# Another order of the work in the first and the last tile, and the output bias added by GpSimd instead of by TensorE

### What does this kernel compute?

```python
def reference(x, c, w_ada, b_ada, w_in, b_in, w_pool, b_pool, ls_pool, w_dw, b_dw,
              ln_conv_g, ln_conv_b, w_pw, b_pw, w_out, b_out, ln_post_g, ln_post_b):
    # x (4, 8192, 1024) f32; u_a, z_a, each half of glu_b, z_b: 512 wide; alpha = 2 ** 0.25
    mod = jax.nn.silu(c) @ w_ada + b_ada
    shift, scale, gate = jnp.split(mod, 3, axis=-1)
    h = layer_norm(x) * (1.0 + scale[:, None, :]) + shift[:, None, :]
    proj = h @ w_in + b_in
    u_a, z_a, glu_b, z_b = proj[..., :o1], proj[..., o1:o2], proj[..., o2:o3], proj[..., o3:]
    pooled = causal_multiscale_pool(u_a)      # trailing means over 2, 4, 8, 16 tokens, minus the token
    y_a = jnp.einsum("bsgc,gcd->bsgd", pooled, w_pool) + b_pool
    y_a = y_a.reshape(y_a.shape[0], y_a.shape[1], D_POOL) * ls_pool * jax.nn.silu(z_a)
    v = glu_b[..., :D_CONV] * jax.nn.sigmoid(glu_b[..., D_CONV:])
    v = causal_depthwise_conv(v, w_dw, b_dw)  # 31 taps
    v = jax.nn.silu(layer_norm(v) * ln_conv_g + ln_conv_b)
    y_b = (v @ w_pw + b_pw) * jax.nn.silu(z_b)
    y = jnp.concatenate([y_a, y_b], axis=-1) @ w_out + b_out
    return layer_norm(DEEPNORM_ALPHA * x + gate[:, None, :] * y) * ln_post_g + ln_post_b
```

### What was edited?

The bias `gate * b_out / ALPHA` is made once as a bf16 tile `gbt` of 128 rows, and GpSimd adds it to each 128x1024 tile of x (`bias`) before VectorE's residual multiplies that by `ALPHA`; the 64 matmuls by `bprow` are gone. In the first tile the statistics' arithmetic comes before three of the four pooled groups, ScalarE writes two parts of the second tile's `hT` ahead of the square root `std_c(0)` and takes one small square root earlier, nine matmuls that overwrite an unused bank stand ahead of the first projection, and GpSimd takes the statistics of two x tiles before it issues three weight loads. In the last tile four output groups of the tile before, with their residuals, come before `stats` and the z projections, and the square root comes before the z evictions. At the end VectorE applies the last gain and bias to two blocks of 128 rows (`NL + 2`, `NL + 3`) in place of one. The bank order follows (`pf_groups`, left out below, as are the declarations).

```diff
@@ -331,7 +333,7 @@
             e.dma_start(out=gate, in_=rows[0:1, :].broadcast_to([128, D])).then_inc(S["d_brow"], 16)
-            e.dma_start(out=boutst[0:1, :], in_=rows[1:2, :]).then_inc(S["d_bout"], 16)
+            e.dma_start(out=boutst, in_=rows[1:2, :].broadcast_to([128, D])).then_inc(S["d_bout"], 16)
             for n in range(9, 12):
@@ -364,17 +366,16 @@
             store(4 * b + 3)
-            for s in range(2):
-                store(NL + s)
-            n = NL + 3
-            for h in range(2):
-                e.wait_ge(S["affd"], h + 1)
-                e.dma_start(out=y[n * 128:(n + 1) * 128, h * 512:(h + 1) * 512],
-                            in_=fb(n)[:, h * 512:(h + 1) * 512]).then_inc(S["d_stl"], 16)
-            store(NL + 2)
+            store(NL)
+            store(NL + 1)
+            for n in (NL + 2, NL + 3):
+                for h in range(2):
+                    e.wait_ge(S["affd"], 2 * (n - NL - 2) + h + 1)
+                    e.dma_start(out=y[n * 128:(n + 1) * 128, h * 512:(h + 1) * 512],
+                                in_=fb(n)[:, h * 512:(h + 1) * 512]).then_inc(S["d_stl"], 16)
             for r in range(NF):
                 e.wait_ge(S["d_st%d" % r], 16 * (NT - 1))
-            e.wait_ge(S["d_stl"], 80)
+            e.wait_ge(S["d_stl"], 96)
@@ -471,15 +472,13 @@
                         e.wait_ge(S["foldp"], 4)
-                        e.wait_ge(S["bprow"], 2)
                 bk = take("op", b, i)
...
                            else ybk(b)[:, kc - 4, s * 128:(s + 1) * 128])
-                    e.matmul(bk[:], lhsT=lhs, rhs=wout[:, kc, h * 512:(h + 1) * 512],
-                             start=(kc == 0), stop=False)
-                e.matmul(bk[:], lhsT=onesbf[:], rhs=bprow[:, h * 512:(h + 1) * 512],
-                         start=False, stop=True).then_inc(S["op"], 1)
+                    ins = e.matmul(bk[:], lhsT=lhs, rhs=wout[:, kc, h * 512:(h + 1) * 512],
+                                   start=(kc == 0), stop=(kc == 7))
+                ins.then_inc(S["op"], 1)
@@ -511,6 +510,11 @@
             ins.then_inc(S["mod"], 1)
+
+            wide = onesbf[:].unsqueeze(1).broadcast_to([128, 4, 128])
+            for n in range(9):
+                e.matmul(bank("sig", 0, 0)[:].rearrange("p (a b) -> p a b", b=128), lhsT=ident[:], rhs=wide,
+                         start=True, stop=True)
@@ -551,19 +555,22 @@
                     conv(k, i)
-                mid = 4 if 1 < k < NT - 1 else 0
+                mid = 4 if k > 1 else 0
                 for i in range(mid):
                     out_proj(b, i)
+                if k == NT - 1:
+                    stats(k)
                 for j in range(4):
                     in_proj("za", k, j, 4 + j)
-                stats(k)
+                if k < NT - 1:
+                    stats(k)
                 for j in range(4):
...
                 else:
-                    for i in range(6):
+                    for i in range(4, 6):
                         out_proj(b, i)
@@ -716,14 +723,19 @@
                 za_out(0, j)
-            for i in range(4):
-                square(0, i)
+            square(0, 0)
+            square(0, 1)
             norm_x(7)
+            square(0, 2)
+            square(0, 3)
             norm_x(8)
...
             zb_out(0, 1)
+            e.activation(out=sqt[:], in_=epst[:], func=AF.Sqrt).then_inc(S["sqt"], 1)
+            h_out(1, 0)
+            h_out(1, 1)
             std_c(0)
-            for c in range(8):
+            for c in range(2, 8):
                 h_out(1, c)
@@ -751,16 +763,19 @@
                     square(k, i)
+                if not more:
+                    std_c(k)
                 for j in range(4):
...
                 zb_out(k, 0)
-                std_c(k)
+                if more:
+                    std_c(k)
                 for j in range(1, 4):
                     zb_out(k, j)
-                mid = 1 < k < NT - 1
+                mid = k > 1
                 if mid:
@@ -772,10 +787,11 @@
             final(4 * b + 3)
-            for n in range(NL, NL + 3):
+            for n in range(NL, NL + 2):
                 std_f(n)
...
                 final(n)
+            std_f(NL + 2)
             std_f(NL + 3)
@@ -898,10 +914,7 @@
                 e.wait_ge(S["op"], 8 * b + i + 1)
-                if n < NL:
-                    e.wait_ge(S["d_f%d" % r], 16 * (n // NF + 1))
-                else:
-                    e.wait_ge(S["d_fl%d" % (n - NL)], 16)
+                e.wait_ge(S["f_b"], n + 1)
                 half = fb(n)[:, h * 512:(h + 1) * 512]
@@ -994,14 +1007,15 @@
             stats_x(7)
+            conv_out(0, 0)
+            conv_out(0, 1)
             stats_x(8)
-            for i in range(4):
-                conv_out(0, i)
+            conv_out(0, 2)
+            conv_out(0, 3)
             pooled_out(0, 0)
-            pooled_out(0, 1)
-            pooled_out(0, 2)
             conv_norm(0)
-            pooled_out(0, 3)
+            for g in range(1, 4):
+                pooled_out(0, g)
@@ -1027,15 +1041,13 @@
                     e.wait_ge(S["d_bout"], 16)
-                    e.memset(bprow[:], 0.0).then_inc(S["bprow"], 1)
-                    e.wait_ge(S["bprow"], 1)
-                    e.tensor_tensor(out=bprow[0:1, :], in0=gate[0:1, :], in1=boutst[0:1, :],
-                                    op=ALU.mult).then_inc(S["bprow"], 1)
+                    e.scalar_tensor_tensor(out=gbt[:], in0=gate, scalar=1.0 / ALPHA, in1=boutst,
+                                           op0=ALU.mult, op1=ALU.mult).then_inc(S["gbt"], 1)
                     e.wait_ge(S["d_wout"], 16 * 8)
...
                                                in1=gate, op0=ALU.mult, op1=ALU.mult).then_inc(S["fold"], 1)
-                mid = 4 if 1 < k < NT - 1 else 0
+                mid = 4 if k > 1 else 0
                 for i in range(4):
@@ -1062,22 +1074,24 @@
-                    n = NL + 3
-                    r = n % NF
-                    recip_f(n)
                     e.wait_ge(S["d_gpb"], 16)
-                    for h in range(2):
-                        half = fb(n)[:, h * 512:(h + 1) * 512]
-                        e.scalar_tensor_tensor(out=half, in0=half, scalar=fmv[r][:, 0:1],
-                                               in1=gpbt[:, h * 512:(h + 1) * 512],
-                                               op0=ALU.subtract, op1=ALU.mult).then_inc(S["f_t"], 1)
-                    e.wait_ge(S["f_rs"], 4)
-                    for h in range(2):
-                        half = fb(n)[:, h * 512:(h + 1) * 512]
-                        e.wait_ge(S["f_t"], h + 1)
-                        e.scalar_tensor_tensor(out=half, in0=half, scalar=frs[r][:],
-                                               in1=gpbt[:, D + h * 512:D + (h + 1) * 512],
-                                               op0=ALU.mult, op1=ALU.add).then_inc(S["affd"], 1)
+                    for n in (NL + 2, NL + 3):
+                        r = n % NF
+                        if n == NL + 3:
+                            recip_f(n)
+                        e.wait_ge(S["f_mv"], n + 1)
+                        for h in range(2):
+                            half = fb(n)[:, h * 512:(h + 1) * 512]
+                            e.scalar_tensor_tensor(out=half, in0=half, scalar=fmv[r][:, 0:1],
+                                                   in1=gpbt[:, h * 512:(h + 1) * 512],
+                                                   op0=ALU.subtract, op1=ALU.mult).then_inc(S["f_t"], 1)
+                        e.wait_ge(S["f_rs"], n - NL + 1)
+                        for h in range(2):
+                            half = fb(n)[:, h * 512:(h + 1) * 512]
+                            e.wait_ge(S["f_t"], 2 * (n - NL - 2) + h + 1)
+                            e.scalar_tensor_tensor(out=half, in0=half, scalar=frs[r][:],
+                                                   in1=gpbt[:, D + h * 512:D + (h + 1) * 512],
+                                                   op0=ALU.mult, op1=ALU.add).then_inc(S["affd"], 1)
@@ -1149,6 +1163,15 @@
                                 op=ALU.add).then_inc(S["aff"], 1)
+
+            def bias(n):
+                if n == 0:
+                    e.wait_ge(S["gbt"], 1)
+                if n < NL:
+                    e.wait_ge(S["d_f%d" % (n % NF)], 16 * (n // NF + 1))
+                else:
+                    e.wait_ge(S["d_fl%d" % (n - NL)], 16)
+                e.tensor_tensor(out=fb(n), in0=fb(n), in1=gbt[:], op=ALU.add).then_inc(S["f_b"], 1)
@@ -1173,14 +1196,15 @@
                 load_win(g)
+            e.wait_ge(S["init"], 4)
+            rs_x(5)
+            rs_x(6)
             e.dma_start(out=wpw[:], in_=w_pw.rearrange("(k p) n -> p k n", p=128)).then_inc(S["d_wpw"], 16)
...
                         ).then_inc(S["d_wg"], 16)
-
-            e.wait_ge(S["init"], 4)
-            for n in range(5, 9):
-                rs_x(n)
+            rs_x(7)
+            rs_x(8)
```

(48 more changed lines are left out.)

### What does the profiler show before the change?

One profiled execution on the slowest core, in us unless ns is written; L12 is line 12 of the kernel. 1 busy time (PEld: TensorE's weight loads), 2 busy tenths in 40 slices (PEclk: granted clock), 3 DMA queues, 4 the chain that ended last, 5 costly groups with the idle time before them and its releaser, 6 DMA issues.

```text
span 590.7 us, 12719 instructions; the slowest of 8 cores (586.5 to 590.7 us)
## 1 busy us (share of the span) xinstructions
PE 514.8 (87%) x4121; PEld 268.4 (45%) x4121; DVE 372.1 (63%) x548; ACT 297.2 (50%) x396; POOL 347.9 (59%) x363
## 2 busy tenths in 40 slices
PE   0047987798999999999999999999999999999970
PEld 0043564245544465446544654465446454564430
DVE  2669424858379745865576558665766573548867
ACT  2343143662836347644666556744774386154350
POOL 8000015555866856785478547864787369555796
PEclk9999989698999989999999999999999999999995
DMA  8999999479931478338823692249325812582123
GB/s 158 193 167 158 191 226 198 81 101 232 214 85 51 114 183 206 74 92 179 233 47 109 185 234 39 108 141 231 95 80 147 209 22 86 123 274 37 43 101 142
DMA packets 68033, 82.51 MB, mean 140 GB/s; under 512 B 29921, under 2 KB 52065, under 8 KB 67842
## 3 DMA queue, kind: packets, MB, share of 16 engines
q1 hardware_dynamic: 58082, 66.03, 43.0%
q0 software_dynamic: 9888, 15.66, 17.7%
HBM read 64.57 MB, written 16.78 MB: 138 GB/s over the span
## 4 chain that ended last, share of the span: by engine, by line
PE 62%; DMA 11%; POOL 8%; DVE 7%; issue 5%; SPq 3%; ACT 2%; DVEq 1%; ACTq 0%; POOLq 0%
PE pF L410 33%; PE pF L479 15%; PE pF L432 5%; DMA xin<-x 4%; PE pF L455 4%; DMA wout<-w_out 3%; SPq L312 2%; DMA ubuf<-wtab 2%; POOL wout L1216 2%; PE pF L481 2%; DMA arena<-arena 2%; DVE arena L887 2%; POOL scr L1121 1%; DVE arena L893 1%; POOL scr L1125 1%
## 5 line engine op out<-in xcount | busy, mean ns | idle before, releaser
L410 PE MATMUL pF<-hT,win 128*128 128x512 bf16 x1280 | 287.4, 383 | 12.6 <-ACT hT L609 7.0
L410 PEld LDWEIGHTS pF<-hT,win 128*128 128x128 bf16 x1280 | 125.2, 98 | 165.0 <-issue 20.3
L479 PE MATMUL pF<-wout,arena 128*128 128x512 bf16 x448 | 105.8, 379 | 0.0
L1121 POOL TENSOR_TENSOR scr<-ubuf 128x527 f32<-128x527 f32 x32 | 34.1, 1064 | 84.0 <-DVE arena L862 76.8
L1148 POOL TENSOR_TENSOR fball<-fball,gpbt 128x1024 f32<-128x1024 f32 x28 | 66.0, 2356 | 4.2 <-ACT fball L660 4.0
L1150 POOL TENSOR_TENSOR fball<-fball,gpbt 128x1024 f32<-128x1024 f32 x28 | 65.9, 2354 | 4.0
L479 PEld LDWEIGHTS pF<-wout,arena 128*128 128x128 bf16 x448 | 43.5, 98 | 51.7
L822 DVE SCALAR_TENSOR_TENSOR vsrc<-pF,colt,arena 128x512 bf16<-128x512 f32 x32 | 36.0, 1139 | 35.1 <-PE pF L410 25.4
L660 ACT ACTIVATE fball<-fball,fstat 128x1024 f32<-128x1024 f32 x28 | 34.4, 1238 | 40.6 <-POOL fstat L1110 40.6
L589 ACT ACTIVATE xn<-xin,lstat 128x1024 bf16<-128x1024 f32 x32 | 39.4, 1242 | 30.7 <-POOL lstat L1100 30.5
L862 DVE SCALAR_TENSOR_TENSOR arena<-scr,ubuf 128x512 bf16<-128x512 f32 x32 | 22.0, 689 | 49.7 <-POOL scr L1129 31.5
(11 more groups left out here) (125 smaller groups left out, 682.4 us busy)
## 6 DMA issues: line engine op xcount, KB each, us to landing
xin<-x SPq DMA_DIRECT2D x35, 512.0 KB, 10.2
fball<-x SPq DMA_DIRECT2D x28, 512.0 KB, 7.3
y<-fball SPq DMA_DIRECT2D x28, 512.0 KB, 2.6
win<-w_in POOLq DMA_DIRECT2D x5, 1024.0 KB, 51.9
v<-vsrc SPq DMA_DIRECT2D x64, 68.0 KB, 2.6
arena<-arena SPq DMA_DIRECT2D x64, 64.0 KB, 2.4
wout<-w_ada POOLq DMA_DIRECT2D x4, 512.0 KB, 16.8
arena<-w_ada POOLq DMA_DIRECT2D x4, 512.0 KB, 29.7
```

The costliest lines, as they stand in the source:

```text
L410: ins = e.matmul(bk[:], lhsT=win[:, kc, m * 128:(m + 1) * 128], rhs=hT[k % 2][:, kc, :], start=(kc == 0), stop=(kc == 7))
L479: e.matmul(bk[:], lhsT=lhs, rhs=wout[:, kc, h * 512:(h + 1) * 512], start=(kc == 0), stop=False)
L1121: ins = e.tensor_tensor(out=a[:, 1:W], in0=src[:, 1:W], in1=src[:, 0:W - 1], op=ALU.add)
```

### How long did it take before?

| | value |
|---|---|
| time, median of 3 runs (lowest to highest) | 593.34 us (593.07 to 595.67) |
| profiled execution, its own time | 592.28 us |
| its span on the slowest core (all cores) | 590.7 us (586.5 to 590.7) |
| TensorE matmul busy | 514.8 us, 87% |
| VectorE busy | 372.1 us, 63% |
| ScalarE busy | 297.2 us, 50% |
| GpSimd busy | 347.9 us, 59% |
| chain that ended last, TensorE's part | 62% |
| mean granted TensorE clock, by core | 0.967 to 0.977 |

### What was predicted before the run?

TensorE was taken to bound the kernel from about 270 us until the last tile's convolution. From 593.3 us, 10.4 for removed matmuls and 8 at the start came off, 1.5 at the end was added: 576.4; predicted 576.5 us, range 570 to 585.

### What happened to the run time?

The edit cost 5.1% of the run time.

| | before | after |
|---|---|---|
| time, median of 4 runs (lowest to highest) | 593.21 us (592.59 to 595.67) | 622.91 us (622.69 to 624.4) |
| ratio after to before, 95% interval | | 1.0507 (1.0475 to 1.0539) |
| span of the slowest core (all cores) | 590.7 us (586.5 to 590.7) | 621.1 us (616.0 to 621.1) |
| TensorE busy, GpSimd busy | 87%, 59% | 83%, 67% |
| mean granted TensorE clock, by core | 0.967 to 0.977 | 0.945 to 0.953 |

The change made the kernel 5% slower.

What follows compares the result with a forecast made beforehand.

Steps and rivals of the forecast that it cites:

- some 10 us of slack: GpSimd in each tile of about 61 us: with 32 additions it keeps some 10 us spare, so no new bound.
- The price of the additions: GpSimd: 32 additions priced like its 128x1024 operations at 2.36 us each, 75 us in all.
- TensorE's gain of 10.4 us: TensorE ahead of the last tile's convolution: 48 of the 64 removed matmuls, at 0.21 us each, save 10.4 us.
- 10.4 and 2.2: Removed matmuls: 48 ahead of the last tile's convolution save 10.4 us, ten behind the last tile's normalisation return 2.2 us.
- The start: First tile: TensorE resumes about 8 us earlier; 8 us net with the clock's gain and nine filler matmuls included.
- its next wait, for lnv: TensorE near the start: after resuming earlier, this wait gives part of the clock's gain back; 8 us net.
- the four groups moved ahead: Last tile: residuals of four early output groups delay the pooled group and window sum, moving normalisation 4.8 us later.
- The end: Behind the last tile's normalisation: ten removed matmuls return 2.2 us, the split final affine about 1 us.
- the split of the last affine: End of the kernel: final affine divided two and two between GpSimd and VectorE returns about 1 us.
- The way named for the other side: Additions wait for x loads and stores, window sums come late, GpSimd binds: 4 us a tile, 28 us, about 604 us; slower 0.02.

### Why was the prediction wrong?

Forecast were 576.5 us (570 to 585) with 0.95 for faster; measured were 622.9 us against 593.2, slower by 5.07% (4.75 to 5.39).

**The main cause: GpSimd's additions of the bias turned its in-order stream into the pace of every tile.** With the bias back on TensorE and all other edits kept, the kernel took 4.2 us less than before; with the additions alone and the old orders it took 44.6 us more. The convolutions of the middle tiles, 61.3 us apart in the mean before, came 65.4 us apart. The stretch from the second tile's convolution to the last's makes 24.3 of the 30.4 us in the profiled span, and in the last tile GpSimd's lateness made 9 of 14.1 us.

**The step that failed: "each tile then keeps some 10 us of slack on it, so I expect no new bound".** It divided busy time by the span (and by its own figures, 348 and 75 of 591 us, that leaves 17 us of a 61 us tile, not 10). GpSimd did wait 15 us a tile, but for VectorE, between its window sums. The additions need x, and the loads of x stood on SyncE's queue behind two stores, the second of which waits for GpSimd's own last operation of the tile before. Each tile thus began with a load just issued, and GpSimd idled for x 6.5 us a tile (32.6 us in five), most of it ahead of the window sums. Work and wait both count: with the two loads issued ahead of the stores and nothing else changed the loss fell from 29.7 to 7.8 us; with the additions cut to 64 of 1024 columns and the wait kept, to 0.4 us; with both, the kernel came 5.3 us under before. "DMA: Bandwidth & Descriptors" in the Trainium skill, section on the anatomy of one DMA, says that DMA engines do not wait on semaphores and the issuing sequencer waits before dispatch; the trace agrees, as the loads started only 5.6 us after the first of the two stores ahead of them (335.53 and 341.16).

**A cost that the prediction did not name.** The additions moved GpSimd's and VectorE's work on top of each other. GpSimd's additions on 521 elements within the window sums took 1.99 us in the mean in place of 1.06, 9.3 us more in five tiles, and VectorE's reads of the sums 1.14 us in place of 0.69. With the additions cut to 64 columns the reads were back at 0.70 us, and with the loads issued early as well the additions on 521 elements at 1.24. No run took this cost away alone, so its share of the loss is open.

**The price of the additions was near.** I took 2.36 us each, 75 us in all; measured were 2.16 us.

**TensorE's gain of 10.4 us was right in its rule and had no effect.** With no bias at all the middle tiles came 59.3 us apart in place of 61.0, which is eight matmuls of 0.216 us. In the changed kernel TensorE was not what the tiles waited for. Even with neither the matmuls nor the additions the kernel as a whole was only 8.7 us under before, and with the matmuls put back 4.2 us under: they were worth 4.5 us there, where 10.4 and 2.2 had been counted, as the slowest core lost some 6 us around a hole of 2.95 us in the last tile's convolution, of which the last section has more.

**The start gave 6 us, forecast were 8.** TensorE resumed the second tile's matmuls 9 us earlier (8 forecast) and ran them at the full granted clock. Then it waited 7.38 us (forecast as "its next wait, for lnv"): the normalised convolution came only 5.9 us earlier than before, and ScalarE's sigmoid, which TensorE needed, stands behind it. The next 16 matmuls took 6.37 us in place of 3.62.

**The last tile: 4.8 us were forecast for the four groups moved ahead, and 5.0 measured** with the bias back on TensorE (38.2 us from convolution to pointwise matmuls, before 33.2). The mechanism was right as well: the third window sum waited 6.80 us for VectorE's read behind the four residuals. The measured change has 14.1, as GpSimd came to its window sums late. The end, forecast as 2.2 and about 1 us less, was 2.0 less, and it was 2.1 less with the ten matmuls put back; with no bias at all it was 3.0 less. So the new orders gave most of it, and the ten matmuls at most 1 us. That it was the split of the last affine was not tried alone.

**The way named for the other side was the right one** (additions that wait for loads and stores in GpSimd's in-order stream), its price of 4 us a tile was that of the middle, 604 us was too low since the removed matmuls were still counted and the last tile's share was not, and a chance of 0.02 was far from what the rows allowed: the rows it rested on did not show when x lands.

### What carries over to other kernels?

An engine's share of busy time says nothing about where in its stream the idle time lies; before moving work onto an in-order engine, list what it waits for in one period and what the new work would wait for. If that input comes through a queue in which an instruction waits for the same engine's last output, there is a ring, and the period cannot be shorter than its length (operation, store, load, operation). Taking work out of such a ring gives back less than the work, as the wait for the load grows: here nearly all of the additions' 8.5 us a tile went, and the tile became 3.4 us shorter. Issuing two loads ahead of the stores, with all of the work kept, made it 2.7 us shorter.

### What did the runs show of the hardware?

GpSimd's additions on 525 and 521 elements take 1.06 us and 1.05 us when VectorE leaves it alone, and 1.06 and 2.92 us where VectorE's 3 us subtraction on 2048 bf16 elements runs beside the second. GpSimd's timeline of the changed kernel, the same pair of operations twice:

```profile
295.89 1.06 POOL L1139 TENSOR_TENSOR scr<-scr 128x525 f32<-128x525 f32 x1
297.10 1.05 POOL L1143 TENSOR_TENSOR scr<-scr 128x521 f32<-128x521 f32 x1
...
302.13 1.06 POOL L1139 TENSOR_TENSOR scr<-scr 128x525 f32<-128x525 f32 x1
303.33 2.92 POOL L1143 TENSOR_TENSOR scr<-scr 128x521 f32<-128x521 f32 x1
```

VectorE beside it: its subtraction, and ahead of that a read of a window sum, which takes 0.69 us alone and 2.38 beside GpSimd's addition of the bias at 298.11:

```profile
298.39 2.38 DVE L878 SCALAR_TENSOR_TENSOR arena<-scr,ubuf 128x512 bf16<-128x512 f32 x1 [3.85 <-POOL scr L1143]
...
302.31 3.02 DVE L903 TENSOR_TENSOR arena<-arena,meansb 128x2048 bf16<-128x2048 bf16 x1
```

The Trainium skill, "GPSIMD Engine Reference", section 1, says that GpSimd shares its SBUF interfaces with VectorE, in contention with instructions that have two SBUF inputs. The trace agrees in kind: the subtraction has two SBUF inputs, and GpSimd's operation took 2.8 times as long.

TensorE paid for its rests beyond the rests. After a wait of 4.33 to 5.02 us the 160 convolution matmuls took 6.0 to 7.1 us, at a granted clock of 0.64 to 0.78, and not 4.90 us at 1.00, and the mean granted clock of the cores fell from 0.967 to 0.977 before to 0.945 to 0.953 after.

In three kernels with shorter tiles (the two loads of x ahead of the stores; this and additions of 64 columns; no output bias at all) a convolution had holes of 2.0 to 3.6 us without a semaphore behind them, 12 on all cores together. The traces have a lead. The pages of these kernels list a DMA queue "q8 instruction" with 35 packets, 0.57 MB in all, 16 KB each. In each of the 12 holes TensorE resumed 2.2 to 2.5 us after such a packet had started, and of all 35 holes of over 0.8 us in the experiments' six kernels it did so in 34 after 2.2 to 2.6 us. On core 0 of the kernel with loads and columns both edited, TensorE stopped at 442.47, the packet started at 442.5, and TensorE resumed at 444.86. That TensorE waited for its own instructions is therefore likely, but no run tried it.
